# A layer with product-key experts: head 1 selected behind head 0, and the first V weights in two halves

**Trace summary.** One profiled execution on the slowest core, in us unless ns is written; L12 is line 12 of the kernel. 1 busy time (PEld: TensorE's weight loads), 2 busy tenths in 40 slices (PEclk: granted clock), 3 DMA queues, 4 the chain that ended last, 5 costly groups with the idle time before them and its releaser, 6 DMA issues.

```text
span 1858.1 us, 16215 instructions
## 1 busy us (share of the span) xinstructions
PE 1558.2 (84%) x5412; PEld 917.5 (49%) x5414; DVE 1097.0 (59%) x1525; ACT 406.4 (22%) x584; POOL 841.8 (45%) x1091
## 2 busy tenths in 40 slices
PE   8999999999798989777777767777777777877897
PEld 8998888789654444322222223222222223333486
DVE  6667646555865555556565555655556565554755
ACT  4435445331101110110111011011101101111254
POOL 1000000001665768566566756666666666566400
PEclk9999999999999999999999999999999999999999
DMA  7445545858999999999999999999999999999952
GB/s 255 159 149 169 181 136 174 292 195 316 365 382 419 422 417 422 417 423 421 421 422 422 421 422 422 421 422 421 422 422 422 422 422 422 421 414 421 388 194 78
DMA packets 130627, 648.33 MB, mean 349 GB/s; under 512 B 14157, under 2 KB 14265, under 8 KB 64265
## 3 DMA queue, kind: packets, MB, share of 16 engines
q0 software_dynamic: 74640, 542.41, 70.7%
q1 hardware_dynamic: 55728, 105.09, 16.7%
q10 hardware_dynamic: 200, 0.06, 0.0%
HBM read 645.42 MB, written 2.10 MB: 348 GB/s over the span
## 4 chain that ended last, share of the span: by engine, by line
PE 31%; POOL 31%; issue 19%; DMA 14%; DVE 2%; ACT 1%; POOLq 0%; DVEq 0%; ACTq 0%; SPq 0%
PE acc L1534 16%; DMA v_ring<-in_peer_v_dram,idxv 12%; POOL v_ring L486 9%; POOL u_ring L479 9%; POOL tick L485 9%; PE acc L1565 4%; PE acc L1850 3%; POOL tick L478 3%; PE mix L1534 2%; PE mix L1850 2%; DMA u_ring<-in_peer_u_dram,idxu 2%; PE acc L1751 1%; PE mix L1608 1%; PE acc L1551 1%; DVE u_ring L1322 1%
## 5 line engine op out<-in xcount | busy, mean ns | idle before, releaser
L1322 DVE CUSTOM_DVE_ANT_0 u_ring<-u_ring,xn 128x2048 f32<-128x2048 f32 x256 | 586.7, 2292 | 469.8 <-DMA u_ring<-in_peer_u_dram,idxu 465.4
L1850 PE MATMUL mix<-v_ring,diag 128*128 128x512 f32 x1024 | 481.6, 615 | 136.2 <-DMA v_ring<-in_peer_v_dram,idxv 114.1
L1850 PE MATMUL acc<-v_ring,diag 128*128 128x512 f32 x960 | 440.7, 603 | 139.9 <-DMA v_ring<-in_peer_v_dram,idxv 136.6
L1850 PEld LDWEIGHTS mix<-v_ring,diag 128*128 128x128 f32 x1024 | 191.4, 195 | 400.5 <-issue 239.1
L1850 PEld LDWEIGHTS acc<-v_ring,diag 128*128 128x128 f32 x960 | 174.3, 190 | 404.2 <-issue 222.0
L485 POOL TENSOR_TENSOR tick<-tick 128x1 f32<-128x1 f32 x224 | 196.1, 875 | 305.3 <-PE mix L1850 154.2
L781 ACT ACTIVATE diag<-ident,wgt 128x128 f32<-128x128 f32 x240 | 92.2, 398 | 816.9 <-PE mix L1850 435.9
L479 POOL DMA_INDIRECT u_ring<-in_peer_u_dram,idxu x224 | 227.8, 1017 | 35.6 <-issue 32.1
L486 POOL DMA_INDIRECT v_ring<-in_peer_v_dram,idxv x224 | 223.8, 999 | 35.3 <-issue 6.5
L929 DVE TENSOR_TENSOR w_lo<-raw,w_hi 128x2048 fp32r<-128x2048 f32 x63 | 144.4, 2292 | 139.4 <-ACT w_hi L596 138.3
L596 ACT ACTIVATE w_hi<-raw 128x2048 fp32r<-128x2048 f32 x64 | 122.4, 1914 | 203.3 <-PE acc L1534 146.0
(11 more groups left out here) (326 smaller groups left out, 1517.2 us busy)
## 6 DMA issues: line engine op xcount, KB each, us to landing
raw<-in_w_in_dram SPq DMA_DIRECT2D x48, 1024.0 KB, 5.1
raw<-in_w_out_dram SPq DMA_DIRECT2D x16, 1024.0 KB, 5.4
raw<-in_w_ple_gate_dram SPq DMA_DIRECT2D x16, 1024.0 KB, 5.8
raw<-in_peer_query_dram SPq DMA_DIRECT2D x5, 1024.0 KB, 5.1
qw_u<-in_peer_query_dram SPq DMA_DIRECT2D x4, 1024.0 KB, 15.3
qw_v<-in_peer_query_dram SPq DMA_DIRECT2D x4, 1024.0 KB, 9.1
u_ring<-in_peer_u_dram,idxu POOLq DMA_INDIRECT x256, 16.0
v_ring<-in_peer_v_dram,idxv POOLq DMA_INDIRECT x248, 14.9
```

Of the source, the lines that this page charges most:

```text
L1322: V.tensor_tensor_reduce(out=u_ring[:, k % DEEP, :], in0=u_ring[:, k % DEEP, :], in1=xn2[:, b, :], scale=1.0, scalar=0.0, op0=ALU.mult, op ...
L1850: ins = T.matmul(pairs[j // 2][:, (j % 2) * CW:(j % 2 + 1) * CW], diag[:, k % DEEP, :], v_ring[:, k % DEEP, j * CW:(j + 1) * CW], start=Fa ...
```

**Starting point.**

| what | value |
|---|---|
| median of 3 runs | 1860.09 us (1857.73 to 1861.33) |
| profiled execution, its time | 1860.1 us |
| its span | 1858.1 us |
| TensorE busy | 1558.2 us (84%) |
| VectorE busy | 1097.0 us (59%) |
| GpSimd busy | 841.8 us (45%) |
| gathers' queue, share of 16 DMA engines | 542.41 MB, 70.7% |

**Reference program.**

```python
def block(xb):                                   # 128 tokens
    q = (xb @ w_query).reshape(128, 8, 2, 128)   # 8 heads
    sc = einsum('thpd,hpkd->thpk', q, sub_keys)
    sv, si = top_k(sc, 16)
    cand = sv[:, :, 0, :, None] + sv[:, :, 1, None, :]
    cidx = si[:, :, 0, :, None] * 128 + si[:, :, 1, None, :]
    top_s, pos = top_k(cand, 16)
    idx = take_along_axis(cidx, pos)             # 16 experts of 16384 per token and head
    g = softmax(top_s)
    a = gelu(einsum('thkd,td->thk', expert_u[idx], xb))
    return einsum('thk,thkd->td', g * a, expert_v[idx])
```

**Change tried.** Head 1's query for block 0 is made right behind head 0's, with its own scores, and ends up ahead of the slot releases of the first query weights. Six of the twelve stages of group 1's selection run before the first product, the other six between the first six products. The weights of group 0 are made in two halves of eight. Head 4's query, but for its first quarter, moves from ahead of the V products to between them, and so each later head's by one group. GpSimd asks for group 0's V row k + 3 behind group 1's U row k.

```diff
-        EARLY = 5
+        EARLY = 4
+        FIRST = TOPK // 2
@@ GpSimd, second_group
                         row_u(1, 1, k)
-                        if k >= DEEP:
-                            row_v(0, 1, k)
+                        if 1 <= k < 1 + TOPK - DEEP:
+                            row_v(0, 1, k + DEEP - 1)
@@ ScalarE
                 take_first_query()
+                take_second_query()
+                take_second_scores()
                 softmax_top(0)
                 take_query(0)
                 take_query(1)
                 take_scores(0)
                 take_scores(1)
+                first_gelu()
                 take_query(2)
                 take_query(3)
+                first_diags(range(0, DEEP))
                 take_scores(2)
                 take_scores(3)
-                take_query(4)
-                take_scores(4)
-                gelu_of(0)
+                first_diags(range(DEEP, DEEP + 2))
+                other_gelu()
                 for g in range(1, 2 + PH - EARLY):
                     softmax_top(g)
-                    diags(g - 1)
+                    if g == 1:
+                        first_diags(range(DEEP + 2, FIRST))
+                        first_diags(range(FIRST, TOPK))
+                    else:
+                        diags(g - 1)
@@ VectorE
-                products(0, 0, range(0, 2))
-                dve.wait_ge(score_taken, 2)
-                for k in range(2, TOPK):
+                dve.wait_ge(score_second_taken, 1)
+                for n in range(STAGES // 2):
+                    top_k_stage(1, n)
+                for k in range(TOPK):
                     products(0, 0, (k,))
-                    if k - 2 < STAGES:
-                        top_k_stage(1, k - 2)
-                weights(0)
+                    if k == FIRST:
+                        first_weights()
+                    if k < STAGES // 2:
+                        top_k_stage(1, STAGES // 2 + k)
+                other_weights()
@@ TensorE, first_pair
-                    ins = query(1, range(KQ * q, KQ * q + KQ))
+                    ins = query(1, range(KQ * q, KQ * q + KQ), (1,))
@@ TensorE
                 first_query(3).then_inc(q_first, 1)
                 pe.wait_ge(acc_free[0], gG // 2)
-                query(0, range(0, 2), (1,))
+                query(1, range(0, 2), (0,))
                 pe.wait_ge(keyst_ready, 1)
                 pe.wait_ge(qt_first, 1)
                 score(0, (0,)).then_inc(score_first, 1)
                 last_transposes(1).then_inc(mix_ready, 1)
+                query(1, range(2, KT), (0,)).then_inc(q_second, 1)
+                query(0, range(0, 2), (1,))
+                pe.wait_ge(acc_free[1], gG // 2)
+                pe.wait_ge(qt_second, 1)
+                score(1, (0,)).then_inc(score_second, 1)
                 query(0, range(2, KQ), (1,))
-                query(1, range(0, KQ)).then_inc(u_slot_read, 1)
+                query(1, range(0, KQ), (1,)).then_inc(u_slot_read, 1)
...
                 query(4, range(0, KQ))
                 scores(2)
                 scores(3)
-                query(4, range(KQ, KT)).then_inc(q_ready, 1)
-                scores(4)
@@ TensorE, between V products
-                            if g < PH - EARLY:
+                            if g < PH - EARLY and (g > 0 or k >= KQ):
                                 ins = query(EARLY + g, (k,))
```

More of the change, by code:

```diff
@@ L238, in build @@
             sem(n) for n in ("q_first", "qt_first", "score_first", "score_first_taken"))
+        q_second, qt_second, score_second, score_second_taken = (
+            sem(n) for n in ("q_second", "qt_second", "score_second", "score_second_taken"))
         score_ready, score_taken = sem("score_ready"), sem("score_taken")
@@ L247, in build @@
         top_ready, gelu_ready, w_ready, diag_ready = sem("top_ready"), sem("gelu_ready"), sem("w_ready"), sem("diag_ready")
+        gelu_half, w_half = sem("gelu_half"), sem("w_half")
         exp_ready = sem("exp_ready")
@@ L749, in take_first_query, with take_second_query, take_second_scores @@
                     act.activation(qt_of(0)[:, :, 0:P], first_q.rearrange("p (a t) -> p a t", t=P), ACT.Copy).then_inc(qt_first, 1)
+                def take_second_query():
+                    act.wait_ge(q_second, 1)
+                    act.activation(qt_of(1)[:, :, 0:P], q_bank(1).rearrange("p (a t) -> p a t", t=S)[:, :, 0:P],
+                                   ACT.Copy).then_inc(qt_second, 1)
+                def take_second_scores():
+                    act.wait_ge(score_second, 1)
+                    act.activation(sc[:, 1, :], score_bank(1)[:, 0:2 * NK], ACT.Copy,
+                                   scale=stat[:, 18:19]).then_inc(score_second_taken, 1)
                 def take_query(hh):
@@ L755, in take_query @@
                         act.wait_ge(score_ready, hh - 1)
-                    first = P if hh == 0 else 0
+                    first = P if hh < 2 else 0
                     act.activation(qt_of(hh)[:, :, first:], q_bank(hh).rearrange("p (a t) -> p a t", t=S)[:, :, first:],
@@ L762, in take_scores @@
                     act.wait_ge(score_ready, hh + 1)
-                    for b in range(hh == 0, NB):
+                    for b in range(hh < 2, NB):
                         ins = act.activation(sc[:, b * PH + hh, :], score_bank(hh)[:, b * 2 * NK:(b + 1) * 2 * NK],
@@ L774, in gelu_of, with first_gelu, other_gelu, first_diags @@
                     act.activation(act_a[:, :], dots[:, :], ACT.Gelu_apprx_tanh).then_inc(gelu_ready, 1)
+                def first_gelu():
+                    act.wait_ge(u_free, DEEP + FIRST)
+                    act.activation(act_a[:, 0:FIRST], dots[:, 0:FIRST], ACT.Gelu_apprx_tanh).then_inc(gelu_half, 1)
+                def other_gelu():
+                    act.wait_ge(u_free, DEEP + TOPK)
+                    act.activation(act_a[:, FIRST:], dots[:, FIRST:], ACT.Gelu_apprx_tanh).then_inc(gelu_ready, 1)
+                def first_diags(picks):
+                    if picks[0] == 0:
+                        act.wait_ge(w_half, 1)
+                    if picks[0] == FIRST:
+                        act.wait_ge(w_ready, 1)
+                    for k in picks:
+                        act.wait_ge(v_free, k + 1)
+                        act.activation(diag[:, k % DEEP, :], ident[:, :], ACT.Copy, scale=wgt[:, k:k + 1]).then_inc(diag_ready, 1)
                 def diags(g, picks=range(TOPK)):
@@ L1334, in weights, with first_weights, other_weights @@
                     V.scalar_tensor_tensor(wgt[:, :], ex[:, :], esm[:, 2:3], act_a[:, :], ALU.mult, ALU.mult).then_inc(w_ready, 1)
+                def first_weights():
+                    dve.wait_ge(exp_ready, 1)
+                    V.reciprocal(esm[:, 2:3], esm[:, 1:2])
+                    dve.drain()
+                    dve.wait_ge(gelu_half, 1)
+                    V.scalar_tensor_tensor(wgt[:, 0:FIRST], ex[:, 0:FIRST], esm[:, 2:3], act_a[:, 0:FIRST],
+                                           ALU.mult, ALU.mult).then_inc(w_half, 1)
+                def other_weights():
+                    dve.drain()
+                    dve.wait_ge(gelu_ready, 1)
+                    V.scalar_tensor_tensor(wgt[:, FIRST:], ex[:, FIRST:], esm[:, 2:3], act_a[:, FIRST:],
+                                           ALU.mult, ALU.mult).then_inc(w_ready, 1)
                 dve.wait_ge(const_ready, 2)
@@ L1749, in query @@
                             n0 = (hh % 2) * 2 * P + a * P
-                            into = first_q[:, a * P:(a + 1) * P] if blocks[-1] == 0 else q_bank(hh)[:, a * S + t0:a * S + t1]
+                            into = first_q[:, a * P:(a + 1) * P] if hh == blocks[-1] == 0 else q_bank(hh)[:, a * S + t0:a * S + t1]
                             ins = T.matmul(into, query_slice(c, q)[:, k, n0:n0 + P], t_q[:, kt, t0:t1],
@@ L1782, in scores @@
                     pe.wait_ge(qt_ready, hh + 1)
-                    if hh == 0:
-                        pe.wait_ge(acc_free[1], gG // 2)
+                    if hh == 1:
+                        pe.wait_ge(score_second_taken, 1)
                     if hh >= 2:
                         pe.wait_ge(score_taken, hh - 1)
-                    score(hh, range(hh == 0, NB)).then_inc(score_ready, 1)
+                    score(hh, range(hh < 2, NB)).then_inc(score_ready, 1)
                 def last_transposes(b):
```

**Estimate beforehand.** The gathers were taken to bound the kernel from the middle of the first group to the last gather, so only unused transfer time counts. Terms -3.7 - 3 + 3 gave about -3.6 us: 1856.5 us, range 1850 to 1862.5.

**After the run.** Run time stayed within half a per cent, down by 0.24%.

| kernel | median | lowest to highest | runs | ratio to before |
|---|---|---|---|---|
| before | 1857.74 us | 1856.3 to 1861.33 | 7 | |
| the change | 1852.64 us | 1852.01 to 1858.54 | 7 | 0.9976, 95% interval 0.9966 to 0.9985 |

The ratio is worth 0.0024 x 1857.74 = 4.5 us, by its interval 2.8 to 6.3 us. The kernel is faster by a quarter of a per cent.

The account below looks back on a forecast made before the run.

Parts of the forecast that it names:

- The 3.7 us lost in 500 to 520 us: Transfer time unused there, DMA at 351 and 333 GB/s against 419; most of about 3.7 us was expected back.
- the two waits: TensorE's for the weights until 510.06 us, GpSimd's 5.2 us for the second group's indices; the change removes both.
- The 2 to 3 us for VectorE's full stretches: Between 460 and 540 us, where these go with long GpSimd issues: 2 to 3 us more gained.
- The price of 3 us at the start: Head 1's split query and block 0's part ahead of slot releases delay early U rows; DMA loses about 3 us.
- The other side: Late U rows delay products 12 to 15, early V requests behind them bring nothing, loss stays whole: 1863 us.

**Why the prediction was right in size, and where a term of it was wrong.**

The forecast was 1856.5 us, 3.6 us less, with 46 chances in 100 for faster by over 0.2%. Measured were 4.5 us less (interval 2.8 to 6.3). The measured 1852.64 us itself is 3.9 us under the forecast, as the kernel before took 1857.74 us beside it and not the 1860.09 us from which the forecast was made.

**The main cause.** The gain comes from V products that begin before group 0's last product: they free V slots early, so the gather queue doesn't run thin behind a V request that waits for its slot, and V rows are asked for earlier. Two edits make it possible: half of group 0's weights, and head 4's query out of the way. The first V product moved from 510.06 to 492.21 us (the forecast said near 493), and the request for V row 4, the first that needs a freed slot, from 515.92 to 504.27 us (the forecast said some 10 us), in a trace that reaches the experts 3.4 us later. With the weights made whole again and all else of the change kept, the kernel took 1863.16 us, 4.1 us more than before, and the DMA fell to 26 and 0 GB/s for 10 us. With head 1's early selection alone, weights whole and GpSimd's former order, it took 1858.56 us against 1858.6, no difference. With all but the early selection it was 3.2 us faster (1.5 to 4.8), the larger part of the 4.5. With only GpSimd's former order put back, it was still 3.2 us faster than before (1.5 to 5.0), so most of the gain doesn't need the requests in their new order; the 1.3 us between it and the change is within the noise. What the half weights are worth without the move of head 4's query was not tried. In the kernel before TensorE was through with that query and its scores near 500.7 us and then waited 9.39 us for the weights, so by an estimate from these rows the half weights could bring the first V product to about 500.7 us, and the moved query the rest.

**What bounds the stretch.** The forecast said that the gathers bound the kernel from the middle of the first group, so that only unused transfer time counts. This held: all variants move mostly 410 to 425 GB/s from 95 us behind the first index copy on, and the bytes that each was ahead or behind there (from 6.7 us ahead to 3.5 behind, by one trace each) agree with the ends of their spans to about 2 us.

**The 3.7 us lost in 500 to 520 us.** The change gets 2.5 us back there and 2.1 us more in 520 to 540 us, where the kernel before was still issuing, one behind the other, the requests that had stood behind V row 4. Laid from each kernel's own first index copy, the gain is 4.0 us between 60 and 95 us. Either is a little above the term, and a good part of it lies later than the term was read from. But of the two waits that the forecast named for it only TensorE's counts. A kernel that kept GpSimd's wait for the second group's indices (5.22 us) and had the early V products ran 1409.4 us from its first index copy to its end, as the change did (1409.3); one without that wait and with late V products took no less time than before.

**The 2 to 3 us for VectorE's full stretches: half as large by the one run that tells, and not settled.** The forecast put the slow gathers between 460 and 540 us to VectorE's full stretches, and its sum took the upper end, 3 us. With eleven of the twelve selection stages left out of the kernel before and nothing else changed, the DMA moved 394 GB/s instead of 345 from 20 to 45 us behind the first index copy, so the stages did slow the gathers. But the time fell by 1.5 us, with an interval (-0.2 to 3.3) that holds both nothing and the whole term. With 0.42 us of work put back behind eight products of the change, the rate stayed at 413 GB/s and no loss was clear: 3.9 us ahead of before, interval 2.0 to 5.6, against 4.5. Every second one of these products waits 1.5 to 2.5 us for its row and has room for such work, so VectorE's busy share alone is no measure of what the gathers lose by it.

**The price of 3 us at the start.** It was 2.2 us of bytes at 20 us behind the first index copy, and was made up by 35 us. The forecast took 2.05 us for a half quarter of a query from a row that stood alone; back to back, 64 such matmuls took 7.31 us, so 16 take 1.83 us. Two halves cost 3.66 us against 3.45, which is 0.2 us a quarter and not 0.65. Relative to the first index copy the third U row was requested 2.6 us later than before and not 5, the second and fourth 1.3 and 0.9 us and not 3 to 4. A byte count from one trace is good to an us or two: the kernel with the stages left out pays no such price, and its trace read 1.7 us behind at the same place.

**The other side.** It was named as 1863 us: late U rows delay products 12 to 15 and V requests stand behind them. In part they did: in the change's trace the U rows just ahead of V rows 4 and 5 waited 3.49, 1.95 and 2.81 us for products. But V row 4 was requested 56.9 us behind the first index copy (504.27 - 447.39) where it took 72.0 us, so the requests still came earlier. A kernel of 1863 us does exist, but it is the one with whole weights, where the V request itself stops the queue.

That the forecast and the result lie within 1 us owes something to luck: two terms were forecast too large and cancel, the start (2.2 us for 3) and the stages (1.5 us for 3, by the middle of its interval). The selection as a whole was forecast as -3 + 3 = 0, and alone it measured 0.0 us (interval -1.7 to +1.7).

**What to carry to other kernels.**

Where one in-order queue issues transfers for two rings, a request whose slot isn't free stops all behind it: look at which consumer frees the slot, and let it start on a part of its input (here 8 of 16 weights), then move the requests forward; the requests moved forward without it made the kernel 4.1 us slower than before. When a queue is nearly full, count bytes from the first request on, in each trace from its own start: it shows where a kernel gains and loses when the medians scatter from an earlier stage, to an us or two with one trace each. An engine that waits for what it is accused of delaying has room there, however busy it looks on average: look at its waits, and add work to it before you take work away.

**What the runs showed of the hardware.**

An indirect gather's issue on GpSimd that begins while VectorE runs a product doesn't finish before the product does. Timeline of VectorE and of GpSimd, the kernel before:

```profile
468.48 2.28 DVE L1322 CUSTOM_DVE_ANT_0 u_ring<-u_ring,xn 128x2048 f32<-128x2048 f32 x1
...
474.53 2.27 DVE L1322 CUSTOM_DVE_ANT_0 u_ring<-u_ring,xn 128x2048 f32<-128x2048 f32 x1
...
488.15 2.29 DVE L1322 CUSTOM_DVE_ANT_0 u_ring<-u_ring,xn 128x2048 f32<-128x2048 f32 x1 [2.76 <-DMA u_ring<-in_peer_u_dram,idxu]
```

```profile
469.09 2.47 POOL L492 DMA_INDIRECT u_ring<-in_peer_u_dram,idxu  x1 [0.30 <-issue]
...
475.12 2.50 POOL L498 DMA_INDIRECT v_ring<-in_peer_v_dram,idxv  x1 [0.30 <-issue]
...
487.94 0.93 POOL L498 DMA_INDIRECT v_ring<-in_peer_v_dram,idxv  x1 [0.30 <-issue]
```

The first two products end at 470.76 and 476.80 us, the issues that begin during them at 471.56 and 477.62, some 0.8 us later; in this trace 27 of the 28 issues that begin during a product end 0.80 to 0.84 us behind its end. An issue that begins ahead of a product is not held by it: the third took 0.93 us, though a product began 0.21 us behind its start and ran on for 2.29. The Trainium skill, SBUF — State Buffer, "Who interferes with whom", says that a VectorE instruction with two SBUF inputs contends with a GpSimd instruction that reads SBUF. The product reads both its inputs from SBUF, and the trace agrees where the issue begins second, with 2.47 and 2.50 us for 0.93. What this hold costs the kernel is shown by no run, as the products stand in all of them. With 0.42 us of work put behind eight products of the change, issues of 2.2 to 3.0 us stood beside a rate of 409 and 423 GB/s in 465 to 485 us, so long issues alone don't lower the rate.

TensorE's clock fell in a stretch that the change doesn't touch: in the profiled execution of the change the granted clock was 0.52 of full speed in 255 to 260 us, nearly all of it at the lower of its two levels (1.2 of 2.4 GHz), in the kernel before 1.00. In the 5 us ahead of that both show TensorE busy throughout at 1.00. The first index copy came 3.4 us later, which is what the two windows lost by their clock: 5 x 0.48 + 5 x 0.20 = 3.4 us. Three of the eight traces show this fall, and their first index copies lie at 446.2 to 447.4 us; the five without it have theirs at 442.5 to 444.6. Why the clock fell in some executions and not in others was not tried.
